# Who makes the low parts of the expert weights: GpSimd's half is given to VectorE

## The chip, the cores and the metric

One Trainium2 chip, all 8 cores. Each core computes 128 of the 1024 output rows and reads everything else for itself; the cores exchange nothing. The metric is device time in microseconds of the slowest core. Matrix inputs are float32.

## The reference, cut to what matters

One layer: a gated DeltaNet branch and a sliding-window attention branch, merged and added to x, then a PEER feed-forward with 16384 experts, then a norm. The change lies in PEER:

```
q = (xb @ w_q).reshape(128, HEADS, 2, D_HALF)
s = einsum('thpd,hpnd->thpn', q, sub_keys)      # 8 heads, 2 halves, 128 keys
sv, si = top_k(s, 16)
cand = sv[:, :, 0, :, None] + sv[:, :, 1, None, :]
cv, ci = top_k(cand.reshape(128, HEADS, 256), 16)
e = i1 * 128 + i2                               # which experts
gate = softmax(cv)
act = gelu(einsum('thkd,td->thk', u_emb[e], xb))
out = einsum('thk,thkd->td', gate * act, v_emb[e])
```

## The kernel before, in words

PEER is computed densely: for its 128 tokens each core multiplies with all 16384 rows of u (activations) and then with all of v, both of 64 MB, and a dense matrix of gates, zero where an expert was not chosen, picks the right ones. Everything of the program before that (the two branches, the output projection, the norm, the queries and the scores) is left untouched and ends about 499 us into the profiled execution.

**Units.** u and v come from HBM in 128 units each of 128 partitions x 1024 float32 (512 KB). A unit is loaded by SyncE into a slot (`raw`, 14 slots; five more that hold the gates' small tiles at first, free once the early gate products are done; three more once u is through). To multiply in one pass without losing precision each unit is split in two: `high`, a rounded copy by ScalarE into one of five buffers (line 1210), and `low`, the unit minus its high part, written over the raw unit. TensorE then runs `exact3` for each half of a unit: three matmuls of 512 columns, high x high, high x low, low x high (lines 561 to 563), six to a unit. After the last of them the slot and the high buffer are free: SyncE may load the unit that is next in that slot (line 443), ScalarE may copy the high part of the unit five further on.

**Who makes the low parts.** `on_vector(n)`: even units are VectorE's (`lows`, line 1568), odd ones GpSimd's (`part_low`, line 535). TensorE waits for either by `part_ready`.

**The order on VectorE is written out by hand.** While u units 0 to 63 pass, VectorE also finds the top 16 (`top16`, `choose`, lines 1594 to 1643); `lows(1)` after each group of eight searches keeps units coming. Then TensorE turns the picks (line 948), and 32 gate steps follow, one for each four tokens and one u unit (64 to 95): VectorE writes a set of one-hots (`hots`, one instruction at line 1655, four at 1659, two sets deep), TensorE multiplies them into dense gates (`gates`, line 661), ScalarE copies these out, once for the experts to come (line 1235, into `W`) and once into a small tile (line 1234, two deep), and GpSimd multiplies the small tile into the 16 groups of activations already in `W` (`gate_early`, line 543). The 32nd such product (`gate_mul`) frees the five slots and lets the weights of v be made. VectorE multiplies the later activations in itself (`gate_late`, line 1674). In the v part VectorE also makes `wtlo`, the low part of the gated activations, one 128x512 piece to four units (line 1677); `wthi` is ScalarE's.

**Constants.** UNITS = 256, HIGHS = 5, AHEAD = 8 (units that the high parts run ahead), EARLY = 16, G_STEPS = 32.

Of the kernel before, what the change touches and what calls it, by code (L numbers as in the profile page):

```python
# [13 lines left out]
P = 128  # L14
D = 1024
T = 1024
DC = D // P
# [12 lines left out]
NK = 128  # L30
# [4 lines left out]
EARLY = 16  # L35
MID = 8
U_UNITS = 4 * U_GROUPS
UNITS = U_UNITS + NK
# [3 lines left out]
HIGHS = 5  # L42
AHEAD = HIGHS + 3
HOT_SETS = 2
SQ_RING = 4
G_STEPS = P // 4
BIG = 1.0e30
LOWEST = -3.0e38
BATCHES = [(0, 1, 2), (3, 4, 5), (6, 7)]
# [5 lines left out]
F32 = mybir.dt.float32  # L55
F32R = mybir.dt.float32r
U32 = mybir.dt.uint32
ALU = mybir.AluOpType
# [44 lines left out]
def block_kernel(nc, a, out):  # L103
# [4 lines left out]
    def at(name, shape, kb, dtype=F32):  # L108
        size = 4 * int(np.prod(shape[1:]))
        off = base + int(kb * KB)  # L110
        assert off % 4 == 0 and off + size <= limit, (name, off + size - limit)
        return nc.alloc_sbuf_tensor_at(name, list(shape), dtype, offset=off)

    ctx = ExitStack()
    with ctx:
        def sem(name):
            return ctx.enter_context(nc.semaphore(name))

        ps = ctx.enter_context(nc.psum_tensor("ps", [P, 8, 512], F32))
# [27 lines left out]
        O = 11.4375  # L147
# [75 lines left out]
        wq = [at("wq0", [P, 4, 2 * D], O + 32), at("wq1", [P, 4, 2 * D], O + 96)]  # L223
        qT2 = at("qT2", [P, 16, P], O + 160.125)
        subk = at("subk", [P, 16, P], O + 168.125)
        h2T = at("h2T", [P, DC, P], O + 176.125)
        x2 = at("x2", [P, D], O + 184.125)
        x2sq = at("x2sq", [P, D], O + 180.125)

# [1 line left out]
        W = at("W", [P, NK, P], O)  # L231
# [5 lines left out]
        high_part = at("high_part", [P, HIGHS, 2, HALF], O + 108, F32R)  # L237
# [58 lines left out]
        wo_mm, x2_done, rs2_ready, h2_done, h2_mm, h2_copied, h2_lo = [sem(n) for n in (  # L296
            "wo_mm", "x2_done", "rs2_ready", "h2_done", "h2_mm", "h2_copied", "h2_lo")]
        q_mm, q_copied, s_mm, s_copied = sem("q_mm"), sem("q_copied"), sem("s_mm"), sem("s_copied")
        part_high, low_dve, low_pool, slot_used = sem("part_high"), sem("low_dve"), sem("low_pool"), sem("slot_used")
        gelu_done, at_mm, at_copied, w_done = sem("gelu_done"), sem("at_mm"), sem("at_copied"), sem("w_done")  # L300
        cv_ready, cv_exp, pick_done, pick_mm, rT_done = [sem(n) for n in ("cv_ready", "cv_exp", "pick_done", "pick_mm", "rT_done")]
        hot_ready, gate_mm, gate_mul, gate_copy = sem("hot_ready"), sem("gate_mm"), sem("gate_mul"), sem("gate_copy")
# [48 lines left out]
        def raw_of(n):  # L351
            return raw[slot[n]][:]

        def low_of(n):
            return low_part[slot[n]][:]

        def high_of(n):
            return high_part[:, n % HIGHS]

        def on_vector(n):  # L360
            return n % 2 == 0


        @block.sync
# [105 lines left out]
        def _(pool):  # L470
# [36 lines left out]
            for b, tiles in enumerate(BATCHES):  # L507
# [11 lines left out]
                for s in range(2, LEVELS):  # L519
# [10 lines left out]
                            pool.tensor_tensor(kd[t][:], ktok[t][:], over_n(ekd, t), ALU.mult).then_inc(kb_ready, 1)  # L530
                    if tiles == BATCHES[-1] and s in (2, 4):
                        mod_diag(s // 2 - 1)
            def part_low(n):
                pool.wait_ge(part_high, n + 1)
                pool.tensor_tensor(low_of(n), raw_of(n), high_of(n).bitcast(F32), ALU.subtract).then_inc(low_pool, 1)  # L535

            def gate_early(j):

                pool.wait_ge(gate_copy, j + 1)
                if j == 0:  # L540
                    pool.wait_ge(at_copied, EARLY)
                x = W[:, 0:4 * EARLY, 4 * j:4 * j + 4].rearrange("p e t -> p t e")
                pool.tensor_tensor(x, x, gate[j % 2][:, :, 0:4 * EARLY], ALU.mult).then_inc(gate_mul, 1)  # L543
            for n in range(UNITS):
                if not on_vector(n):
                    part_low(n)
                j = n - AHEAD - 4 * (EARLY - 1)
                if 0 <= j < G_STEPS:
                    gate_early(j)


        @block.tensor
        def _(pe):
# [342 lines left out]


            def part_ready(n):
                if on_vector(n):
                    pe.wait_ge(low_dve, sum(on_vector(i) for i in range(n + 1)))  # L900
                else:
                    pe.wait_ge(low_pool, sum(not on_vector(i) for i in range(n + 1)))

            def gates(j):

# [7 lines left out]
            def u_group(g):  # L913
                bank = 4 + g % 2
                if g >= 2:
                    pe.wait_ge(gelu_done, g - 1)
                else:
                    pe.wait_ge(q_copied, 4)
                for n in range(4 * g, 4 * g + 4):
                    part_ready(n)  # L920
                    for i in range(2):
                        k = 2 * (n % 4) + i
                        mm = exact3(ps[:, bank, :], h2hi[:, k], h2lo[:, k], high_of(n)[:, i], low_of(n)[:, i],
                                    k == 0, k == DC - 1)
                    mm.then_inc(slot_used, 1)
                    if EARLY <= g < EARLY + MID:
                        gates(n - 4 * EARLY)
# [31 lines left out]
            for i2 in range(NK):  # L959
                g, n = i2 // 4, U_UNITS + i2  # L960
                if i2 % 4 == 0:
                    pe.wait_ge(wt_lo, g + 1)
                part_ready(n)
                for half in range(2):
                    mm = exact3(ps[:, 2 + half, :], wthi[:, g % 3, i2 % 4], wtlo[:, g % 3, i2 % 4],
                                high_of(n)[:, half], low_of(n)[:, half], i2 == 0, i2 == NK - 1)
                mm.then_inc(slot_used, 1)
                if i2 == 1:
                    act_turn(U_GROUPS - 1)
# [3 lines left out]
        def _(act):  # L973
# [230 lines left out]
                act.activation(h2hi[:, ks], h2T[:, ks], ACT.Copy).then_inc(h2_copied, 1)  # L1204

            def high(n):
                act.wait_ge(slot_in[slot[n]], 16 * loads[n])
                if n >= HIGHS:
                    act.wait_ge(slot_used, n - HIGHS + 1)
                act.activation(high_of(n).rearrange("p a n -> p (a n)"), raw_of(n).rearrange("p a n -> p (a n)"), ACT.Copy).then_inc(part_high, 1)  # L1210

            def gelu(g):
# [61 lines left out]
        def _(dve):  # L1274
# [286 lines left out]
            def lows(n):  # L1561

                for _ in range(n):
                    while not on_vector(done[0]):
                        done[0] += 1
                    i = done[0]
                    dve.wait_ge(part_high, i + 1)
                    dve.tensor_tensor(low_of(i), raw_of(i), high_of(i).bitcast(F32), ALU.subtract).then_inc(low_dve, 1)  # L1568
                    done[0] += 1

            def lows_to(unit):
                while done[0] < unit:
                    if on_vector(done[0]):
                        lows(1)
                    else:
                        done[0] += 1
# [8 lines left out]
            def top16(m, vals, idx, src, tmp):  # L1585
                def each(f):
                    for j in range(m):
                        op = f(j)
                        if j % 8 == 7 and j < m - 1:
                            lows(1)  # L1590
                    me.mark(op)
                    lows(1)
                    me.wait()
                each(lambda j: dve.max(vals[:, j, 0:8], src[:, j]))
                each(lambda j: dve.max_index(idx[:, j, 0:8], vals[:, j, 0:8], src[:, j]))
                each(lambda j: dve.match_replace(tmp[:, j], vals[:, j, 0:8], src[:, j], LOWEST))
                each(lambda j: dve.max(vals[:, j, 8:16], tmp[:, j]))
                each(lambda j: dve.max_index(idx[:, j, 8:16], vals[:, j, 8:16], tmp[:, j]))
# [7 lines left out]
            cand2 = sc2[:].rearrange("p (h two) n -> p h (two n)", two=2)  # L1606
            me.mark(dve.tensor_tensor(cand.rearrange("p h (a b) -> p h a b", b=TOPK), sv4[:, :, 0, :].unsqueeze(3).to_broadcast(shape),
                                      sv4[:, :, 1, :].unsqueeze(2).to_broadcast(shape), ALU.add))
            lows(2)
# [6 lines left out]
            lows(1)  # L1616
# [4 lines left out]
            lows(1)  # L1621

            def choose(which, keys):

                me.mark(dve.tensor_tensor(eqa[:], cabf[:, which].rearrange("p (h k) -> p h k", h=PH).unsqueeze(3).to_broadcast(shape),
                                          iota[:, 0:TOPK].unsqueeze(1).unsqueeze(1).to_broadcast(shape), ALU.is_equal))
                lows(1)
                me.wait()
                me.mark(dve.tensor_tensor(eqa[:], eqa[:], keys.unsqueeze(2).to_broadcast(shape), ALU.mult))
                lows(1)  # L1630
                me.wait()
                me.mark(dve.tensor_reduce(pick[:, which].rearrange("p (h k) -> p h k", h=PH), eqa[:], AX.X, ALU.add))
                lows(1)
                me.wait()
            for which in range(2):
                choose(which, sif4[:, :, which, :])
            lows_to(4 * (EARLY - 5))
            dve.wait_ge(cv_exp, 1)
            me.mark(dve.tensor_reduce(gsum[:, 1], cv[:], AX.X, ALU.add))
            me.wait()  # L1640
# [21 lines left out]
            hots(0)  # L1662
            lows_to(4 * (EARLY - 1) + AHEAD)
            hots(1)
            for j in range(G_STEPS):
                lows_to(4 * (EARLY - 1) + AHEAD + j + 1)
                if j + 2 < G_STEPS:
                    hots(j + 2)

            def gate_late(i):  # L1670

# [115 lines left out]
```

## Time and profile before

| | |
|---|---|
| median of 3 runs | 1064.2 us (1054.63 to 1095.11) |
| profiled execution | 1063.06 us |
| its slowest core (core 1), first to last instruction | 1061.3 us |
| spans of the eight cores | 1042.3 to 1061.3 us |
| TensorE busy (matmul) | 892.6 us, 84% |
| VectorE busy | 782.2 us, 74% |
| GpSimd busy | 556.2 us, 52% |
| ScalarE busy | 527.9 us, 50% |
| HBM read | 203.53 MB |

PE is TensorE, PEld its weight load, DVE VectorE, ACT ScalarE, POOL GpSimd, SP SyncE (SPq its queue of DMA issues). L1568 is line 1568 of the kernel. Busy time is the union of an engine's instructions; matmuls are pipelined and their ends are modelled, so a matmul's own duration is longer than the step from one start to the next. Stretches are given in us from the span's start.

### The profile page before, as it was taken

Reading aid. Unit: us, or ns where it says so; the run is one execution under the profiler, and the core shown is the slowest. Engines: PE = TensorE matmul, PEld = TensorE weight load, DVE = VectorE, ACT = ScalarE, POOL = GpSimd, SP = SyncE. Lnnn points to the kernel's source line nnn. Section 1 sums busy time; section 2 is a strip of 40 time slices with the busy share of each in tenths; the row PEclk is TensorE's granted clock in tenths of the full one; section 3 lists DMA queues with packets and bytes.
Section 4 is the critical chain, followed back from the end, with each engine's and each line's share of the span. In section 5 each row is a group of like instructions: output and inputs, shape, how many; then the busy total and the mean of one; then the engine's idle time right before and its main releaser. Section 6 shows DMA issues by size and latency. Waiting matters only on the chain.

```text
span 1061.3 us, 12024 instructions; the slowest of 8 cores (1042.3 to 1061.3 us)
## 1 busy us (share of the span) xinstructions
PE 892.6 (84%) x4489; PEld 707.1 (67%) x4489; DVE 782.2 (74%) x964; ACT 527.9 (50%) x813; POOL 556.2 (52%) x256
## 2 busy tenths in 40 slices
PE   6099999988989898989997987776998868778884
PEld 2087878568979886489875775665876646556563
DVE  2897755059668633104998999999799969779996
ACT  4145113845544233033764765555775646556663
POOL 0260000079096360003988776566996858668883
PEclk9599999999999899878887889888999989989998
DMA  8920169022626341983996874444799999989940
GB/s 264 321 87 1 66 210 297 23 62 80 178 62 176 102 159 62 338 276 115 313 308 211 255 245 141 136 126 153 228 323 318 243 223 287 236 279 313 295 185 21
DMA packets 62958, 204.85 MB, mean 193 GB/s; under 512 B 5298, under 2 KB 10034, under 8 KB 61748
## 3 DMA queue, kind: packets, MB, share of 16 engines
q1 hardware_dynamic: 62900, 204.08, 62.9%
q8 instruction: 36, 0.59, 0.2%
q14 instruction: 22, 0.18, 0.1%
HBM read 203.53 MB, written 0.52 MB: 192 GB/s over the span
## 4 chain that ended last, share of the span: by engine, by line
DVE 46%; PE 36%; DMA 10%; ACT 4%; POOL 2%; issue 1%; SPq 0%; DVEq 0%; ACTq 0%
DVE low_part L1568 19%; PE ps L661 10%; DVE hot L1659 8%; DMA raw<-in_v 6%; DVE wtlo L1677 6%; PE ps L561 5%; PE ps L562 4%; PE ps L563 4%; PE ps L667 3%; PE ps L873 3%; DMA ada<-in_adaT 3%; DVE hot L1655 2%; DMA XH<-in_adaT 1%; DVE XH L1280 1%; PE ps L859 1%
## 5 line engine op out<-in xcount | busy, mean ns | idle before, releaser
L535 POOL TENSOR_TENSOR low_part<-raw,high_part 128x1024 fp32r<-128x1024 f32 x128 | 380.6, 2983 | 191.4 <-ACT high_part L1210 191.2
L1210 ACT ACTIVATE high_part<-raw 128x1024 fp32r<-128x1024 f32 x256 | 269.8, 1059 | 160.2 <-PE ps L563 102.9
L1568 DVE TENSOR_TENSOR low_part<-raw,high_part 128x1024 fp32r<-128x1024 f32 x128 | 266.5, 2104 | 48.5 <-ACT high_part L1210 48.4
L561 PE MATMUL ps<-high_part,wthi 128*128 128x512 f32 x256 | 109.8, 429 | 51.3 <-DVE low_part L1568 48.3
L561 PE MATMUL ps<-high_part,h2hi 128*128 128x512 f32 x256 | 115.2, 450 | 9.9 <-POOL low_part L535 4.9
L563 PE MATMUL ps<-high_part,h2lo 128*128 128x512 f32 x256 | 109.2, 427 | 0.0
L562 PE MATMUL ps<-low_part,h2hi 128*128 128x512 f32 x256 | 109.0, 426 | 0.0
L561 PEld LDWEIGHTS ps<-high_part,wthi 128*128 128x128 f32 x256 | 50.3, 196 | 82.7 <-issue 49.7
L562 PE MATMUL ps<-low_part,wthi 128*128 128x512 f32 x256 | 104.1, 407 | 0.0
L563 PE MATMUL ps<-high_part,wtlo 128*128 128x512 f32 x256 | 104.1, 407 | 0.0
L1659 DVE TENSOR_SCALAR hot<-iota,rT 128x128 f32<-128x128 f32 x128 | 88.8, 753 | 0.0
L1677 DVE TENSOR_TENSOR wtlo<-W,wthi 128x512 fp32r<-128x512 f32 x32 | 80.4, 2515 | 3.6 <-ACT wthi L1244 3.6
L501 POOL TENSOR_TENSOR gm<-keep,small 128x512 f32<-128x512 f32 x8 | 8.1, 1046 | 139.7 <-PE ps L667 139.7
L561 PE MATMUL ps<-hhi,whi 128*128 128x512 f32 x128 | 51.7, 404 | 29.4 <-DVE hlo L1308 29.4
L515 POOL TENSOR_TENSOR lowa<-L,masks 128x512 f32<-128x512 f32 x32 | 45.2, 1433 | 55.1 <-DVE L L1493 51.7
L561 PEld LDWEIGHTS ps<-high_part,h2hi 128*128 128x128 f32 x256 | 54.5, 213 | 25.4 <-POOL low_part L535 7.8
L661 PE MATMUL ps<-hot 128*128 128x128 f32 x256 | 42.2, 317 | 32.8 <-DVE hot L1659 32.8
L661 PEld LDWEIGHTS ps<-hot 128*128 128x128 f32 x256 | 39.2, 227 | 41.4 <-DVE hot L1659 39.6
L543 POOL TENSOR_TENSOR W<-W,gate 128x256 f32<-128x256 f32 x32 | 40.0, 1249 | 45.5 <-ACT W L1235 45.5
L563 PEld LDWEIGHTS ps<-high_part,h2lo 128*128 128x128 f32 x256 | 53.8, 210 | 11.9
L562 PEld LDWEIGHTS ps<-low_part,h2hi 128*128 128x128 f32 x256 | 54.0, 211 | 8.7
L563 PEld LDWEIGHTS ps<-high_part,wtlo 128*128 128x128 f32 x256 | 50.4, 197 | 12.0
(301 smaller groups left out, 1696.9 us busy)
## 6 DMA issues: line engine op xcount, KB each, us to landing
raw<-in_u SPq DMA_DIRECT2D x128, 512.0 KB, 6.5
raw<-in_v SPq DMA_DIRECT2D x128, 512.0 KB, 21.4
XH<-in_adaT SPq DMA_DIRECT2D x32, 512.0 KB, 5.2
wg<-in_w_own SPq DMA_DIRECT2D x4, 2048.0 KB, 11.9
wq<-in_w_q SPq DMA_DIRECT2D x2, 4096.0 KB, 35.9
ada<-in_adaT SPq DMA_DIRECT2D x3, 2048.0 KB, 22.6
XH<-in_xT SPq DMA_DIRECT2D x2, 2048.0 KB, 14.1
wraw<-in_w_kv SPq DMA_DIRECT2D x4, 1024.0 KB, 17.6
```

What stands on the lines that cost most here:

```text
L515: pool.tensor_tensor(low[s % 2][w][:], L[w][:], over_h(level[s]), ALU.mult).then_inc(low_ready, 1)
L535: pool.tensor_tensor(low_of(n), raw_of(n), high_of(n).bitcast(F32), ALU.subtract).then_inc(low_pool, 1)
L543: pool.tensor_tensor(x, x, gate[j % 2][:, :, 0:4 * EARLY], ALU.mult).then_inc(gate_mul, 1)
L561: pe.matmul(o, wh, xh, start=start, stop=False)
L562: pe.matmul(o, wh, xl, start=False, stop=False)
L563: return pe.matmul(o, wl, xh, start=False, stop=stop)
L661: return pe.matmul(o, lhsT, rhs, start=True, stop=True)
L667: mm = pe.matmul(ps[:, bank, :], XH[:, k, o0:T], w[:, :, k, :], start=(k == 0), stop=(k == DC - 1))
L1210: act.activation(high_of(n).rearrange("p a n -> p (a n)"), raw_of(n).rearrange("p a n -> p (a n)"), ACT.Copy).then_inc(part_high, 1)
L1568: dve.tensor_tensor(low_of(i), raw_of(i), high_of(i).bitcast(F32), ALU.subtract).then_inc(low_dve, 1)
L1659: e = dve.tensor_scalar(hot[:, j % HOT_SETS, 1, t], iota[:], rT[:, 1, n:n + 1], rT[:, 2, n:n + 1], ALU.is_equal, ALU.mult)
L1677: dve.tensor_tensor(wtlo[:, g % 3], W[:, 4 * g:4 * g + 4], wthi[:, g % 3].bitcast(F32), ALU.subtract).then_inc(wt_lo, 1)
```

## The change

All units are now split by VectorE. GpSimd's loop over the units is deleted, and with it its semaphore `low_pool`; its other part, the product `gate_early`, becomes a function of VectorE's program, called for step j - 1 behind the one-hots of step j + 2. Each place that made one low part makes two (`lows(1)` becomes `lows(2)`, one `lows(2)` becomes `lows(3)`), and one limit of `lows_to` moves by three units. `is_split`, `split_count` and the list NATIVE allow for units that are multiplied without a split; the list is empty, so every unit is split, `split_count(n)` is n, and the `else` branches of TensorE are never built. `h2T` moves onto the masks.

```
@@ constants, buffers
+NATIVE = ()
-        h2T = at("h2T", [P, DC, P], O + 176.125)
+        h2T = at("h2T", [P, DC, P], 1)
@@ which units
-        def on_vector(n):
-            return n % 2 == 0
+        def is_split(n):
+            return n not in NATIVE
@@ GpSimd
-            def part_low(n):
-                pool.wait_ge(part_high, n + 1)
-                pool.tensor_tensor(low_of(n), raw_of(n), high_of(n).bitcast(F32), ALU.subtract).then_inc(low_pool, 1)
-            def gate_early(j):
-                pool.wait_ge(gate_copy, j + 1)
...
-            for n in range(UNITS):
-                if not on_vector(n):
-                    part_low(n)
-                j = n - AHEAD - 4 * (EARLY - 1)
-                if 0 <= j < G_STEPS:
-                    gate_early(j)
@@ TensorE
             def part_ready(n):
-                if on_vector(n):
-                    pe.wait_ge(low_dve, sum(on_vector(i) for i in range(n + 1)))
+                if is_split(n):
+                    pe.wait_ge(low_dve, split_count(n + 1))
                 else:
-                    pe.wait_ge(low_pool, sum(not on_vector(i) for i in range(n + 1)))
+                    pe.wait_ge(slot_in[slot[n]], 16 * loads[n])
@@ VectorE, top16 (and likewise in choose and between the steps)
                         if j % 8 == 7 and j < m - 1:
-                            lows(1)
+                            lows(2)
                     me.mark(op)
-                    lows(1)
+                    lows(2)
...
-            lows_to(4 * (EARLY - 5))
+            lows_to(4 * (EARLY - 5) + 3)
@@ VectorE, gate steps
+            def gate_early(j):
+
+                dve.wait_ge(gate_copy, j + 1)
+                if j == 0:
+                    dve.wait_ge(at_copied, EARLY)
+                x = W[:, 0:4 * EARLY, 4 * j:4 * j + 4].rearrange("p e t -> p t e")
+                dve.tensor_tensor(x, x, gate[j % 2][:, :, 0:4 * EARLY], ALU.mult).then_inc(gate_mul, 1)
             for j in range(G_STEPS):
                 lows_to(4 * (EARLY - 1) + AHEAD + j + 1)
                 if j + 2 < G_STEPS:
                     hots(j + 2)
+                if j:
+                    gate_early(j - 1)
+            gate_early(G_STEPS - 1)
```

## Rows read from the trace of the kernel before

**Rows 1.** The page: TensorE's granted clock, tenths, in 40 slices

```profile
PEclk9599999999999899878887889888999989989998
```

**Rows 2.** Window: us, busy (count) PE, PEld, DVE, ACT, POOL, then PEclk, DMA share, GB/s

```profile
499.10:616.40 117.30, 107.52 (x421) 86.30 (x420) 111.13 (x240) 80.56 (x92) 97.97 (x30) 0.79 0.86 268
```

**Rows 3.** Groups of VectorE, 499.1 to 616.4: busy us, mean ns | idle before

```profile
L1568 DVE TENSOR_TENSOR low_part<-raw,high_part 128x1024 fp32r<-128x1024 f32 x30 | 53.3, 1788 | 5.9 <-ACT high_part L1210 5.8
L1629 DVE TENSOR_TENSOR eqa<-eqa,sif 128x2048 f32<-128x2048 f32 x2 | 6.8, 3377 | 0.0
...
L1601 DVE CAST sif<-si 128x256 f32<-128x256 uint32 x1 | 2.5, 2479 | 0.0
...
L1607 DVE TENSOR_TENSOR sc<-sv 128x2048 f32<-128x2048 f32 x1 | 2.3, 2279 | 0.0
...
L1643 DVE TENSOR_TENSOR pick<-cv,gsum 128x128 f32<-128x128 f32 x1 | 1.9, 1922 | 0.0
...
L1618 DVE CAST cabf<-cab 128x256 f32<-128x256 uint32 x1 | 0.3, 280 | 0.0
```

**Rows 4.** Chain of waits from 520 us: start us, us, what

```profile
543.12 2.62 DVE cv L1594 x8
```

**Rows 5.** Chain of waits, 600 to 650

```profile
605.13 0.26 PE ps L562
...
641.21 0.60 DVE hot L1655
641.81 1.03 DVE hot L1659 x4
642.84 1.13 DVE low_part L1568
...
644.58 4.32 DVE hot L1659 x4
```

**Rows 6.** Groups by form, whole span

```profile
L1210 ACT ACTIVATE high_part<-raw 128x1024 fp32r<-128x1024 f32 x256 | 269.8, 1059 | 160.2 <-PE ps L563 102.9 <-DMA raw<-in_v 42.4 <-PE ps L873 14.7
...
L543 POOL TENSOR_TENSOR W<-W,gate 128x256 f32<-128x256 f32 x32 | 40.0, 1249 | 45.5 <-ACT W L1235 45.5
...
L1235 ACT ACTIVATE W<-ps 128x256 f32<-128x256 f32 x32 | 20.2, 632 | 0.0
...
L1504 DVE TENSOR_TENSOR XT<-XT,ps 128x256 f32<-128x256 f32 x48 | 19.3, 418 | 43.3 <-PE ps L661 43.3
```

**Rows 7.** Chain of waits, 735 to 760: one gate step's matmuls

```profile
745.13 0.91 PE ps L661 x8
```

**Rows 8.** Windows from the first load behind the gates on, columns as in rows 2

```profile
748.70:1029.00 280.30, 231.91 (x941) 173.93 (x939) 254.56 (x119) 172.80 (x187) 216.04 (x74) 0.96 0.94 276
...
820.00:940.00 120.00, 93.26 (x351) 68.69 (x349) 98.68 (x44) 65.48 (x71) 79.52 (x29) 0.93 0.95 246
940.00:1000.00 60.00, 48.62 (x191) 35.58 (x189) 58.55 (x25) 39.93 (x44) 50.62 (x18) 0.97 0.98 309
```

**Rows 9.** Loads: issue ns min/median/max, first and last start; last row: us to landing

```profile
L443 SPq DMA_DIRECT2D raw<-in_u x33: 327/328/328, 620.5 to 738.3; - x33
...
L443 SPq DMA_DIRECT2D raw<-in_u x1: 327/327/327, 748.7 to 748.7; - x1
...
L443 SPq DMA_DIRECT2D raw<-in_v x127: 327/1325/10040, 767.6 to 1011.8; - x127
...
DMA to landing us min/median/max: 13.5/21.4/35.3
```

**Rows 10.** The last two loads, as in rows 9

```profile
L443 SPq DMA_DIRECT2D raw<-in_v x2: 432/743/1054, 1011.8 to 1012.9; - x2
...
DMA to landing us min/median/max: 15.6/15.7/15.7
```

**Rows 11.** Chain of waits, 1012 to 1061: the last expert matmul

```profile
1049.90 0.24 PE ps L563
```

**Rows 12.** Instructions of tile wthi: duration ns min/median/max, first and last start

```profile
L1677 DVE TENSOR_TENSOR wtlo<-W,wthi x32: 678/2882/2897, 794.5 to 1039.7; 128x512 fp32r<-128x512 f32 x32
```

More of the change, by code:

```diff
@@ L298, in block_kernel @@
         q_mm, q_copied, s_mm, s_copied = sem("q_mm"), sem("q_copied"), sem("s_mm"), sem("s_copied")
-        part_high, low_dve, low_pool, slot_used = sem("part_high"), sem("low_dve"), sem("low_pool"), sem("slot_used")
+        part_high, low_dve, slot_used = sem("part_high"), sem("low_dve"), sem("slot_used")
         gelu_done, at_mm, at_copied, w_done = sem("gelu_done"), sem("at_mm"), sem("at_copied"), sem("w_done")
@@ L355, in low_of, with split_count @@
             return low_part[slot[n]][:]
+        def is_split(n):
+            return n not in NATIVE
+        def split_count(n):
+            return sum(is_split(i) for i in range(n))
+        split_units = [n for n in range(UNITS) if is_split(n)]
         def high_of(n):
-            return high_part[:, n % HIGHS]
-        def on_vector(n):
-            return n % 2 == 0
+            return high_part[:, split_count(n) % HIGHS]
         @block.sync
@@ L532, in _ @@
                         mod_diag(s // 2 - 1)
-            def part_low(n):
-                pool.wait_ge(part_high, n + 1)
-                pool.tensor_tensor(low_of(n), raw_of(n), high_of(n).bitcast(F32), ALU.subtract).then_inc(low_pool, 1)
-            def gate_early(j):
-                pool.wait_ge(gate_copy, j + 1)
[L540 to L543, printed above, removed]
-            for n in range(UNITS):
-                if not on_vector(n):
-                    part_low(n)
-                j = n - AHEAD - 4 * (EARLY - 1)
-                if 0 <= j < G_STEPS:
-                    gate_early(j)
         @block.tensor
@@ L922, in u_group @@
                         k = 2 * (n % 4) + i
-                        mm = exact3(ps[:, bank, :], h2hi[:, k], h2lo[:, k], high_of(n)[:, i], low_of(n)[:, i],
-                                    k == 0, k == DC - 1)
+                        if is_split(n):
+                            mm = exact3(ps[:, bank, :], h2hi[:, k], h2lo[:, k], high_of(n)[:, i], low_of(n)[:, i],
+                                        k == 0, k == DC - 1)
+                        else:
+                            mm = pe.matmul(ps[:, bank, :], h2T[:, k], raw_of(n)[:, i], start=(k == 0), stop=(k == DC - 1))
                     mm.then_inc(slot_used, 1)
@@ L964, in _ @@
                 for half in range(2):
-                    mm = exact3(ps[:, 2 + half, :], wthi[:, g % 3, i2 % 4], wtlo[:, g % 3, i2 % 4],
-                                high_of(n)[:, half], low_of(n)[:, half], i2 == 0, i2 == NK - 1)
+                    if is_split(n):
+                        mm = exact3(ps[:, 2 + half, :], wthi[:, g % 3, i2 % 4], wtlo[:, g % 3, i2 % 4],
+                                    high_of(n)[:, half], low_of(n)[:, half], i2 == 0, i2 == NK - 1)
+                    else:
+                        mm = pe.matmul(ps[:, 2 + half, :], W[:, i2], raw_of(n)[:, half], start=(i2 == 0), stop=(i2 == NK - 1))
                 mm.then_inc(slot_used, 1)
@@ L1206, in high @@
             def high(n):
+                if not is_split(n):
+                    return
                 act.wait_ge(slot_in[slot[n]], 16 * loads[n])
-                if n >= HIGHS:
-                    act.wait_ge(slot_used, n - HIGHS + 1)
+                if split_count(n) >= HIGHS:
+                    act.wait_ge(slot_used, split_units[split_count(n) - HIGHS] + 1)
                 act.activation(high_of(n).rearrange("p a n -> p (a n)"), raw_of(n).rearrange("p a n -> p (a n)"), ACT.Copy).then_inc(part_high, 1)
@@ L1563, in lows @@
                 for _ in range(n):
-                    while not on_vector(done[0]):
+                    while not is_split(done[0]):
                         done[0] += 1
                     i = done[0]
-                    dve.wait_ge(part_high, i + 1)
+                    dve.wait_ge(part_high, split_count(i + 1))
                     dve.tensor_tensor(low_of(i), raw_of(i), high_of(i).bitcast(F32), ALU.subtract).then_inc(low_dve, 1)
@@ L1572, in lows_to @@
                 while done[0] < unit:
-                    if on_vector(done[0]):
+                    if is_split(done[0]):
                         lows(1)
@@ L1608, in _ @@
                                       sv4[:, :, 1, :].unsqueeze(2).to_broadcast(shape), ALU.add))
-            lows(2)
+            lows(3)
             me.wait()
@@ L1615, in _ @@
             me.mark(dve.tensor_copy(gsum[:, 0], cv[:, :, 0]))
-            lows(1)
+            lows(2)
             me.wait()
@@ L1620, in _ @@
             me.wait()
-            lows(1)
+            lows(2)
             def choose(which, keys):
@@ L1626, in choose @@
                                           iota[:, 0:TOPK].unsqueeze(1).unsqueeze(1).to_broadcast(shape), ALU.is_equal))
-                lows(1)
+                lows(2)
                 me.wait()
                 me.mark(dve.tensor_tensor(eqa[:], eqa[:], keys.unsqueeze(2).to_broadcast(shape), ALU.mult))
-                lows(1)
+                lows(2)
                 me.wait()
                 me.mark(dve.tensor_reduce(pick[:, which].rearrange("p (h k) -> p h k", h=PH), eqa[:], AX.X, ALU.add))
-                lows(1)
+                lows(2)
                 me.wait()
```

## The prediction

> **What bounds the kernel now.** I read the page's slices first, then windows, then the chain of waits stretch by stretch, then the DMA rows. All numbers are core 1's, the slowest (span 1061.3 us). The expert phase is four stretches with four different limits, so one share of busy time says nothing.
>
> *Top-k stretch, 499.1 to 616.4.* VectorE is busy 111.1 of 117.3 us and TensorE 107.5 at a granted clock of 0.79 [rows 2]: both near full. One unit is six matmuls of 0.26 us, 1.6 us [rows 5].
>
> *Gate stretch, 616.4 to 741.1.* The chain runs on VectorE alone, without a gap, with a period of 7.68 us for two gate steps: 0.60 + 1.03 (a set of one-hots), 1.13 (a low part), 0.60 + 4.32 (the next set) [rows 5]. Equal work takes 1.03 or 4.32 us: the long one falls on a GpSimd instruction. A low part on VectorE takes 1.13 us here, and 1.79 us on average in the top-k stretch [rows 3, 5].
>
> *Load stretch, 748.7 to 1028.6.* In the gate stretch a load is issued in 0.33 us; for the v units the median issue takes 1.3 us and the longest 10 us, and landing 21 us [rows 9]. So the issue itself is blocked by a full queue; the DMA share is 0.95 to 0.98 at rates between 246 and 309 GB/s [rows 8]. VectorE stands in the chain here too, but the transfers are the bound: faster engines cannot make data land sooner.
>
> *Tail.* The last load lands at 1012.9 + 15.7 = 1028.6 [rows 10]; the last expert matmul ends at 1050.1 [rows 11]. These 21.5 us are data landed but not yet worked off, at VectorE's contended pace.
>
> **The change, part by part.**
>
> *The 128 low parts of GpSimd go to VectorE.* The price of one is 1.13 us, from a row in which GpSimd stands still or does not collide; the upper bound is the contended mean of 1.79 us [rows 3, 5]. I take 1.13, because nothing runs on GpSimd any more.
>
> *Top-k stretch.* VectorE's own work is 111.1 - 53.3 = 57.8 us [rows 2, 3]. Part of it is collision: two products of 2048 elements average 3.4 us where another of that size takes 2.3 (2.2 us in all), a cast takes 2.5 us where an equal one takes 0.3, and the last product, of 128 elements, 1.9, for which I take 0.3 too [rows 3]. Without these 6.0 us, 51.8 are left. The 60 low parts of units 4 to 63 cost 67.8. The last eleven also wait for ScalarE's copies, which wait for TensorE: some 2 us. Sum 121.6 against 117.3: **+4 us**. The low parts now come two at a time behind each group of eight searches, 2.6 + 2.3 = 4.9 us for two units in the second search [rows 4], where TensorE needs 3.2; it falls back there and not at the start, and its gaps of 1.7 us lie inside the sum.
>
> *Gate stretch.* Per step: one set of one-hots 0.60 + 1.03, one low part 1.13, and the moved product. This was a GpSimd instruction of 1.25 us [rows 6]; on VectorE no row has it. Nearest is the update of XT, also 128x256, at 0.42 us [rows 6]; lower bound 0.3, upper bound GpSimd's 1.25. I take 0.42. It issues one instruction and a new wait, for ScalarE's gate copy. Behind that wait stand the next low part and the next set of one-hots, and TensorE waits for both; but the copy asked for is that of the step before, whose one-hots were written two steps earlier, so it is there. Step: 3.18 us. With four low parts ahead, 4.5 us, and 64 waits of about 0.04 us, 2.6 us: 32 x 3.18 + 7.1 = 108.9. TensorE needs 1.4 + 0.9 = 2.3 us a step [rows 7, 11]; ScalarE a copy of 1.06, one of 0.63 [rows 6] and one more of about that length, also 2.3. The last product ends at 616.4 + 4.3 + 108.9 = 729.6 and the loads for the five slots behind the gates, whose wait is on that product, start there instead of at 748.7 [rows 9]: **-19 us**, the +4 included.
>
> *Load stretch.* The same 77 MB behind a full queue at the same mean of 276 GB/s take the same 280 us [rows 8]. VectorE needs 4 x 1.13 + 0.68 = 5.2 us for four v units instead of 7.3 [rows 5, 12], 1.3 us a unit where a unit of 512 KB lands each 1.9: the gain is hidden, **0 us**. The cover is the DMA rate; next late are TensorE at 1.4 us a unit and ScalarE at 1.2.
>
> *Tail.* What remains after the last landing is a copy 1.06 [rows 6], a low part 1.13, six matmuls 1.4 and one or two units queued in front: 6 us instead of 21.5, **-15 us**.
>
> *GpSimd's last work in this phase goes.* Its queue holds nothing else, no DMA either. *h2T moves to another address*: it now lies on the masks, last read long before it is written; no wait, 0 us. *The branches for units without a split* are never taken, since the list is empty: 0 us.
>
> Sum: 1061.3 - 19 - 15 = 1027, with the 1.8 us around the span 1029. That execution took 1063.1 against a median of 1064.2, so on the median's footing **1030 us**.
>
> **The rivals.**
>
> *A. The transfers go faster too.* The rate is not constant: 246 GB/s in one stretch, 309 in another [rows 8]. If the slow stretch comes of something that the change removes, 77.4 MB at 309 take 250 instead of 280 us: **1000 us**. For: the slow part has no visible cause. Against: the queue was full in it, whatever the engines did. The Trainium skill (HBM Reference, "Specifications (TRN2)") gives each of two streaming cores about 358 GB/s; by it the load stretch would take 216 us and the whole 966. No stretch of rows 8 reaches that, the trace disagrees. Chance 0.12.
>
> *B. The gate stretch keeps its length.* Four engines hand each step on (one-hots, matmuls, copy, product), and the product now holds up the next one-hots. If product and wait together cost 1.1 us rather than 0.42, the step is back at 3.84 us and only the tail is gained: **1050 us**. For: waits for gate matmuls stand all over this stretch. Against: two sets and two gate tiles give a slack of one full step. Chance 0.14.
>
> *C. The granted clock stays low.* It was 0.79, between its two levels, in the dense top-k stretch and rose in the gate stretch, when TensorE idled [rows 1, 2]. With denser gates it may stay. A step then needs 2.8 us of TensorE, still under 3.18, and a v unit 1.6, still under 1.9; the last u units, paced by TensorE and loads together, lose some 6 us and the tail 1: **1038 us**. The Trainium skill (TensorE: Matmul & The Clock Gate, "Part 1: The HAM clock gate") has a peak-current limiter that takes a die to 13/16 while three or more cores run dense matmuls. The digits of 8 in rows 1 agree for the first half of the phase; the 9s behind it, with TensorE as busy, do not. Chance 0.08.
>
> *D. Slower.* VectorE becomes the bound everywhere, because its low part does not fall to 1.13 us (if what slows it were the landing transfers or ScalarE on the same tiles). It decides from 1.7 us on: (4 x 1.7 + 0.68) / 4 passes the 1.9 us of a landing. At the 1.79 us of rows 3 the top-k stretch gets 40 us and the gate stretch 24 us longer than in my sum, and a v unit costs 1.96 us, 10 us more in all: **1100 us**. Against: in rows 5 a low part takes 1.13 us while loads land and ScalarE works. Chance 0.04.
>
> *E. Nothing of it happens*, because GpSimd keeps its work: the diff removes its loop, chance 0.01, 1064 us.
>
> **How the numbers follow.** My forecast, 1030, gets 0.61. Its unknown costs: the product on VectorE between 0.3 and 1.25 us (-4 to +27), the tail between 4 and 15 us, the load rate by a few per cent of 280 us. A range from **996 to 1054** takes in the centres of A, B and C and most of the forecast's bounds; it leaves out D, the page's 966 and the far ends of the others, together 2 in 10. What a measurement can tell from no change is 2%, so 1043 and 1085. Faster: 0.61 x 0.93 + 0.12 + 0.07 = 0.76. Slower: D, 0.04. Same: the rest, 0.20.
>
> **What would show it.** In the changed profile: GpSimd idle from about 480 on; all low parts near 1.2 us, and no 4.3 us one-hots; the gate steps 3.2 us apart; the first load behind the gates about 19 us earlier; issue times in the v units again over 1 us and the load stretch again near 280 us; 4 to 8 us from the last landing to the last matmul; VectorE idle in the v units, where it was full. I am wrong if the loads' stretch shrinks or stretches by over 10 us, if the product costs more than 0.6 us, or if the top-k stretch grows by more than 10 us.

## The result and the profile after

The change is faster: the median of ten runs is 1036.4 us (1033.5 to 1045.8) against 1059.1 us of ten runs of the kernel before (1053.1 to 1095.1). The ratio is 0.979, with a 95% interval of 0.975 to 0.983: clear of noise, though whether it is a full 2% is not settled by this chip alone. On another chip the same two kernels gave 0.971 (0.966 to 0.976). Forecast were 1030 us and a ratio of 0.968. In some executions of any kernel the cores of one die run longer at a lower granted clock (the one of 1095.1 us is such); the ratios, and the medians of the experiments below, leave these out.

The profiled execution of the changed kernel took 1026.2 us, span 1024.4 on its slowest core (core 5). That is shorter than every other run of it, by up to 20 us, so I read mechanisms and single instructions from it, and sizes from the runs.

The page of the changed kernel, part 1: busy us, share of the span, instructions.

```profile
PE 882.7 (86%) x4489; PEld 693.6 (68%) x4489; DVE 719.5 (70%) x1124; ACT 528.8 (52%) x813; POOL 136.8 (13%) x96
```

VectorE has 160 instructions more than before (128 low parts, 32 products) and is busy 63 us less. GpSimd keeps only its work of the earlier phases.

The three stretches of the changed kernel's core 5, columns as in [rows 2]: top-k, gates, and from the first load behind the gates to the last landing.

```profile
501.30:622.70 121.40, 108.77 (x420) 86.22 (x419) 119.63 (x269) 80.69 (x92) 0.00 (x0) 0.79 0.87 260
622.70:737.00 114.30, 91.45 (x497) 71.42 (x496) 113.26 (x230) 74.10 (x114) 0.00 (x0) 0.99 0.58 175
737.00:1008.00 271.00, 238.53 (x985) 179.30 (x984) 212.23 (x203) 180.62 (x194) 0.00 (x0) 0.96 0.95 285
```

Against [rows 2] the top-k stretch has grown from 117.3 to 121.4 us. The gate stretch, 132.3 us from the first one-hots to the last product before (616.4 to 748.7), takes 114.3. The load stretch took 271 us against 280 [rows 8], still at a DMA share of 0.95.

The chain of waits of the changed kernel in the gate stretch (start us, us, what) answers to [rows 5]:

```profile
640.46 0.63 DVE W L1669
641.09 1.12 DVE low_part L1565
642.21 0.60 DVE hot L1652
642.81 1.03 DVE hot L1656 x4
643.84 0.63 DVE W L1669
```

One step is 0.63 + 1.12 + 0.60 + 1.03 = 3.38 us, each step like the next. The 4.32 us set of one-hots is gone. Where those 3.3 us came from is seen in the kernel before, GpSimd's timeline at the same place (start us, us, instruction, idle before):

```profile
643.68 1.70 POOL L543 TENSOR_TENSOR W<-W,gate 128x256 f32<-128x256 f32 x1 [2.81 <-ACT W L1235]
645.33 2.36 POOL L535 TENSOR_TENSOR low_part<-raw,high_part 128x1024 fp32r<-128x1024 f32 x1
647.65 0.91 POOL L543 TENSOR_TENSOR W<-W,gate 128x256 f32<-128x256 f32 x1
```

The second and third together last 3.2 us, and VectorE's four one-hots take 4.32 us from 644.58 on [rows 5], 3.3 more than the other set of the pair: it looks as if VectorE stood still while GpSimd worked, which `pool_busy` below tests. It does not hold for every instruction of VectorE. The eight searches of [rows 4], 2.62 us from 543.12 on, ran beside this low part of GpSimd's:

```profile
543.02 2.38 POOL L535 TENSOR_TENSOR low_part<-raw,high_part 128x1024 fp32r<-128x1024 f32 x1 [0.98 <-ACT high_part L1210]
```

Their mean is 404 ns in the kernel before and 406 ns in the changed one, so these searches lost nothing.

The loads of v in the changed kernel, issue ns min/median/max, and us to landing, answer to [rows 9]:

```profile
L449 SPq DMA_DIRECT2D raw<-in_v x122: 428/1314/10890, 769.2 to 991.7; - x122
...
DMA to landing us min/median/max: 16.3/20.7/35.1
```

They are as slow to issue and to land as before: the queue is full. What is waited for has shifted, though. For ScalarE (waits of the whole span: us, times, longest):

```profile
ACT high_part L1207 <- DMA raw<-in_v: 79.7, 98, 9.5
```

Before this was 42.4 us [rows 6]. The chain of waits by engine, share of the whole span, first the kernel before, then the changed one:

```profile
DVE 46%; PE 36%; DMA 10%; ACT 4%; POOL 2%; issue 1%; SPq 0%; DVEq 0%; ACTq 0%
PE 41%; DVE 31%; DMA 21%; ACT 4%; issue 1%; POOL 1%; SPq 1%; DVEq 0%; ACTq 0%
```

In the load stretch alone (from 770 us to the last landing) the loads of v make 24% of the chain before and 73% after; the low parts and `wtlo` on VectorE make 66% before and 6% after. The last unit is worked off 5.2 us after it lands at 1008.0; before it was 21.5 us on core 1 [rows 10, 11], and 16.2 us as the mean of the eight cores (13.8 to 21.5).

### The profile page after: what moved, and what is told of

It is laid out like the page before. It is cut to its first block, busy times and chain, and to the rows that moved or that the text cites. A ratio compares the mean times of both kernels' runs of the same rounds, so it can differ in the third digit from the quotient of the medians.

```text
span 1024.4 us, 12024 instructions; the slowest of 8 cores (1000.6 to 1024.4 us)
## 1 busy us (share of the span) xinstructions
PE 882.7 (86%) x4489; PEld 693.6 (68%) x4489; DVE 719.5 (70%) x1124; ACT 528.8 (52%) x813; POOL 136.8 (13%) x96
## 4 chain that ended last, share of the span: by engine, by line
PE 41%; DVE 31%; DMA 21%; ACT 4%; issue 1%; POOL 1%; SPq 1%; DVEq 0%; ACTq 0%
DMA raw<-in_v 17%; PE ps L650 10%; DVE low_part L1565 10%; PE ps L550 6%; PE ps L551 5%; PE ps L552 5%; PE ps L862 3%; PE ps L656 3%; DVE hot L1656 3%; DMA ada<-in_adaT 3%; DVE hot L1652 2%; DVE W L1669 2%; PE ps L848 2%; DVE XH L1277 1%; PE ps L817 1%
## 5 line engine op out<-in xcount | busy, mean ns | idle before, releaser
L1565 DVE TENSOR_TENSOR low_part<-raw,high_part 128x1024 fp32r<-128x1024 f32 x256 | 307.3, 1220 | 76.6 <-ACT high_part L1207 74.1
L552 PE MATMUL ps<-high_part,h2lo 128*128 128x512 f32 x256 | 106.5, 416 | 0.0
L551 PE MATMUL ps<-low_part,h2hi 128*128 128x512 f32 x256 | 106.4, 416 | 0.0
L650 PE MATMUL ps<-hot 128*128 128x128 f32 x256 | 36.7, 286 | 22.7 <-DVE hot L1656 22.7
L551 PEld LDWEIGHTS ps<-low_part,wthi 128*128 128x128 f32 x256 | 49.9, 195 | 8.6
L650 PEld LDWEIGHTS ps<-hot 128*128 128x128 f32 x256 | 31.3, 191 | 35.1 <-DVE hot L1656 34.7
L1277 DVE CUSTOM_DVE_ANT_0 XH<-XH,silcb 128x1024 f32<-128x1024 f32 x32 | 49.3, 1571 | 5.1 <-DMA XH<-in_adaT 5.0
L650 PE MATMUL ps<-t,X 128*128 128x128 f32 x384 | 49.3, 283 | 2.8 <-ACT t L1152 2.8
L551 PE MATMUL ps<-hlo,whi 128*128 128x512 f32 x128 | 51.0, 398 | 0.0
L552 PE MATMUL ps<-hhi,wlo 128*128 128x512 f32 x128 | 50.8, 396 | 0.0
```

The lines of the kernel that those rows point to most:

```text
L650: return pe.matmul(o, lhsT, rhs, start=True, stop=True)
L1277: dve.tensor_tensor_reduce(slab, slab, c, 1.0, 0.0, ALU.mult, ALU.add, modc[:, b:b + 1]).then_inc(ada_dot, 1)
```

## The experiments

Beside each kernel stands what was put down ahead of its run. "Before" is timed on the same chip in each group. Three stretches are compared throughout: first one-hots to last product (gates), first load behind the gates to last landing (loads), last landing to last expert matmul (tail). Means are over the eight cores of the profiled execution, from the same rows of each core. Before: 132.1, 275.1, 16.2; changed: 114.2, 267.0, 5.1; changed, on the other chip: 114.0, 266.3, 4.7.

### The two halves of the change alone

`u_after_v_before` is the changed kernel with this:

```
+        def on_pool(n):
+            return n >= U_UNITS and n % 2 == 1
...
+            for n in range(UNITS):
+                if on_pool(n):
+                    part_low(n)
...
```

`part_low` is GpSimd's, as in the kernel before.

> The changed kernel, with the odd units of v alone given back to GpSimd. Theory 1 (the gain has two parts, 14 us before the loads take over and 11 us in the tail, and the load stretch is set by the transfers): the first load behind the gates starts as in the changed kernel, the load stretch keeps its 265 to 280 us, and from the last landing to the last matmul it takes 14 to 20 us again; time 1047 us, 11 more than changed. Theory 2 (in the v part VectorE's pace set the time, as its place in the chain of waits says): the load stretch itself gets longer by 8 us or more as well, 1055 us.

Measured: 1047.1 us, the median of two runs and too few for an interval, against 1058.3; gates 114.3, loads 280.9, tail 13.5.

`u_before_v_after` has `return n < U_UNITS and n % 2 == 1` instead, GpSimd's `gate_early` and `lows(1)` as before.

> The counterpart: units of u and the early gate products as before (GpSimd takes half), units of v by VectorE alone. Theory 1: loads behind the gates start as before (746 us), the tail takes 5 us; time 1048 us, some 11 less than before. Theory 2: most of the gain is here, 1040 us or less, with a load stretch 8 us or more shorter than before's 275.

Measured: 1047.0 us, ratio 0.987 (0.982 to 0.993); gates 131.8, loads 271.8, tail 5.0.

So the gain has two parts of about equal size, some 11 us each: for the u part (two runs only) and for the v part (8 to 19 us by the interval). The times are those of theory 1. The stretches are not cleanly those of either theory. With GpSimd back in the v part the load stretch is 14 us longer than in the changed kernel, as theory 2 asked; with VectorE alone there it is only 3 us shorter than in the kernel before, as theory 1 had it. Loads and tail together are 294.4 us in the first of these kernels and 276.8 in the second. The layout experiment below tells why.

### Is it GpSimd's work as such that slows VectorE?

`pool_busy`: the changed kernel, with GpSimd doing work for nobody:

```
...
+            for n in range(UNITS):
+                if n % 2 == 1:
+                    pool.wait_ge(part_high, n + 1)
+                    pool.wait_ge(pool_self, n // 2)
+                    pool.tensor_tensor(h2T[:], h2T[:], h2T[:], ALU.subtract).then_inc(pool_self, 1)
```

> The changed kernel plus useless work on GpSimd: for each odd unit a 128x1024 subtraction on a tile that nobody needs, released with that unit's high part as its low part was before. Nobody waits for it. Theory 1 (the two engines shut each other out while one of them works): VectorE's low parts average 1.7 us or more again, a gate step takes 4.5 us instead of 3.4, the top-k stretch grows by 30 us; time 1090 us or more. Rival (VectorE was slow because of hand-offs between the engines, ScalarE or the landing loads, not because GpSimd worked): low parts stay at 1.2 us and the time at 1036 us.

Measured: 1136.3 us, ratio 1.071 (1.065 to 1.078); gates 144.1, which is 4.5 us a step, loads 291.6, tail 40.3; the top-k stretch is 25 us longer than in the changed kernel. Groups of VectorE, whole span (busy us, mean ns):

```profile
L1572 DVE TENSOR_TENSOR low_part<-raw,high_part 128x1024 fp32r<-128x1024 f32 x256 | 416.2, 1673 | 15.4 <-ACT high_part L1214 15.4
```

The changed kernel has 307.3 us there, 1220 ns each. VectorE and GpSimd in one pair of gate steps, timelines of `pool_busy`:

```profile
692.29 0.67 DVE L1659 TENSOR_TENSOR hot<-iota,rT 128x512 f32<-128x512 f32 x1
692.89 2.72 DVE L1663 TENSOR_SCALAR hot<-iota,rT 128x128 f32<-128x128 f32 x4
...
697.29 0.68 DVE L1659 TENSOR_TENSOR hot<-iota,rT 128x512 f32<-128x512 f32 x1
697.89 1.10 DVE L1663 TENSOR_SCALAR hot<-iota,rT 128x128 f32<-128x128 f32 x4
```

```profile
693.39 1.89 POOL L545 TENSOR_TENSOR h2T<-h2T 128x1024 f32<-128x1024 f32 x1 [6.51 <-ACT high_part L1214]
```

Nobody waits for this subtraction and its data are shared with nobody, yet the one-hots beside it take 2.72 us instead of 1.10, 1.62 more for 1.89 us of GpSimd. The rival (hand-offs, ScalarE, loads) falls: it had low parts of 1.2 us. Theory 1 is right in kind, with low parts and top-k stretch a little under the 1.7 and 30 us that it named. This run is also close to what rival D of the prediction would have been: at a low part of 1.67 us VectorE alone cannot keep up, and the tail is 40 us.

The Trainium skill (SBUF — State Buffer, "Terms") says that VectorE and GpSimd arbitrate for a shared port pair, held for the full instruction, with the loser blocked. These rows agree for the one-hots (a tensor with column scalars) and the low parts (two tensors); the searches above were not blocked.

### The early gate product by itself

`gate_on_pool` gives only `gate_early` back to GpSimd, as it was.

> The changed kernel with only the early gate products back on GpSimd, all low parts on VectorE. Theory 1 (exclusion): the product's 0.65 us leaves VectorE, but GpSimd shuts it out for about as long or longer; a gate step takes 3.3 to 3.8 us, time 1036 to 1048 us. Rival (a short product of 256 elements collides little): a step takes 2.75 us, the stretch 20 us less, 1016 us.

Measured: ratio to before 0.975 (0.968 to 0.983), 1019.2 us (1017.9 to 1029.2) against 1051.7; gates 115.9. Timelines of VectorE, then of GpSimd, in one step:

```profile
662.26 1.81 DVE L1676 TENSOR_SCALAR hot<-iota,rT 128x128 f32<-128x128 f32 x4
```

```profile
663.05 0.94 POOL L552 TENSOR_TENSOR W<-W,gate 128x256 f32<-128x256 f32 x1 [2.53 <-ACT W L1252]
```

GpSimd's 0.94 us cost VectorE 0.7, more than the 0.63 that VectorE takes for the same product itself. A step is 3.47 us in its chain of waits against 3.38, where the rival had 2.75. All eight cores of this execution had a granted clock of 0.97 in the top-k stretch; the two cores of the changed kernel that had it too took 113.4 us for the gates. So where the product runs matters by 2.5 us of 113; the low parts are what the change is about. The time of 1019 us lies near the rival's, but the kernel before is 7 us faster on this chip, and the changed kernel was not run beside it here.

`product_turned` changes the order of the elements:

```
-                x = W[:, 0:4 * EARLY, 4 * j:4 * j + 4].rearrange("p e t -> p t e")
-                dve.tensor_tensor(x, x, gate[j % 2][:, :, 0:4 * EARLY], ALU.mult).then_inc(gate_mul, 1)
+                x = W[:, 0:4 * EARLY, 4 * j:4 * j + 4]
+                dve.tensor_tensor(x, x, gate[j % 2][:, :, 0:4 * EARLY].rearrange("p t e -> p e t"), ALU.mult).then_inc(gate_mul, 1)
```

> The changed kernel with the early gate product's elements in another order: the four tokens innermost (contiguous in W, strided in the gate tile) instead of the 64 experts (512 bytes apart in W). In the changed kernel it took 0.65 us, where 256 elements elsewhere took 0.42. If the stride in W is what costs: 0.45 us or less, 7 us of the gate stretch, 1029 us. If it is the same work in any order: 0.65 us and 1036 us. If the short inner loop costs: 0.7 us or more, 1038 us.

Measured: ratio 0.970 (0.966 to 0.975), gates 110.4. The chain of waits of `product_turned`, for the product:

```profile
663.20 0.51 DVE W L1669
```

0.51 instead of 0.63 us: about half of the gap to the 0.42 that I had taken was the order of the elements, and none of the three marks was met. At the same granted clock the stretch is 3.2 us shorter (113.4 to 110.2, at 0.97), seen in every core's profile; in the time it is no more than the intervals allow.

### The top-k stretch

`topk_split`: `on_pool(n)` is `n < 4 * EARLY and n % 2 == 1`, with `lows(1)` there.

> The changed kernel, but in the top-k stretch (units 0 to 63) GpSimd makes the odd low parts, and VectorE one at a place, as before; from unit 64 on VectorE is alone. Theory 1: the top-k stretch goes back from 121 to 117 us and the rest stays, 1032 us. Rival (the change made the top-k stretch longer only because TensorE ran at another clock): 121 us again, 1036 us.

Measured: 1017.0 us against 1051.7, ratio 0.964 (0.960 to 0.968); the stretch takes 119.5 us as the mean, but 117.2 on cores 6 and 7, 118.2 to 121.4 on the others. Neither expectation holds as written: at the lower granted clock (0.79) the four cores average 117.9 us, against 121.5 in the changed kernel, and at the higher one (0.94) the other four average 121.0, against 119.5. More on this is in the last section. The ratio, lower than the changed kernel's 0.971 on the other chip, was not measured beside it on one chip, and I do not read a gain from it.

### What bounds the v part: the layout of v

`v_contig` moves no instruction. v is laid out in HBM unit by unit, so that the 128 rows of a load lie 4 KB apart instead of 512 KB:

```
-                    src = a["v"][:, n - U_UNITS].rearrange("p (a n) -> p a n", a=2)
+                    src = a["v"][n - U_UNITS].rearrange("p (a n) -> p a n", a=2)
...
-        "v": peer_v[0].reshape(NK, NK, D),
+        "v": peer_v[0].reshape(NK, NK, D).transpose(1, 0, 2),
```

> The changed kernel with v laid out in HBM unit by unit, so that the 128 rows of a load lie 4 KB apart instead of 512 KB. It moves the same bytes. Theory 1a (the pitch costs bandwidth, which is why v lands at 277 GB/s and the last u units at 320): v lands at 320 too, the load stretch shrinks from 267 to 240 us, time 1010 us. Theory 1b (the two cores of an HBM domain or all eight together are at their limit): no change, 1036 us. Either way the time must follow the load stretch one for one, if the transfers are the bound; if the engines are, nothing moves even when loads land earlier.

Measured: 995.5 us, ratio 0.940 (0.932 to 0.947); loads 238.7, tail 4.7. The load stretch is 28 us shorter than in the changed kernel, as theory 1a had it; the time fell by more, 41 us between medians. Of the 13 us between the two, 10 are explained: the profiled execution of the changed kernel was that much shorter than its median. `v_contig_before` is the kernel before with the same two lines.

> The kernel before (GpSimd makes half of the low parts) with v laid out unit by unit. Theory 1 (in the kernel before two limits lay close together in the v part: the transfers at 1.9 us a unit and VectorE shut out by GpSimd at 7.3 us for four units, 1.82 us each): with the transfers at 1.6 us a unit the engines take over, loads wait for slots, the load stretch shrinks by 8 to 15 us and the tail grows: 1047 us, a gain of 11 where the changed kernel gained 40. Rival (the layout is worth the same in both): 28 to 40 us, 1025 us.

Measured: 1053.3 us, ratio 1.000 (0.997 to 1.003); loads 252.0, tail 34.3. The engines took over and the tail grew, as theory 1 had it, but of the 23 us by which the load stretch shrank the tail took back 18 and the time shows nothing of the rest, where a gain of 11 us was forecast. The load stretches of the two on their slowest cores, `v_contig` first:

```profile
733.20:975.10 241.90, 233.45 (x986) 173.66 (x986) 212.05 (x202) 181.22 (x195) 0.00 (x0) 1.00 0.98 319
```

```profile
754.70:1005.90 251.20, 214.60 (x896) 159.78 (x895) 246.61 (x114) 164.02 (x178) 206.16 (x70) 0.99 0.92 307
```

and the issue of their loads of v from 800 us on, in the same order:

```profile
L449 SPq DMA_DIRECT2D raw<-in_v x95: 433/1292/4335, 799.5 to 948.6; - x95
...
DMA to landing us min/median/max: 17.6/19.0/21.9
```

```profile
L443 SPq DMA_DIRECT2D raw<-in_v x107: 327/328/3817, 798.9 to 988.7; - x107
...
DMA to landing us min/median/max: 3.9/6.1/18.4
```

The same layout is worth 3 to 4% with VectorE alone (0.940 against 0.979, and on the other chip, with the product turned too, 0.940 against 0.971) and nothing in the kernel before. With VectorE alone the queue stays full (median issue 1.3 us) and the transfers, now at 319 GB/s, set the time. With GpSimd's half, loads issue freely in 0.33 us and land in 6 us, and the chain of waits is VectorE's all through:

```profile
899.60 2.81 DVE wtlo L1677
902.42 4.47 DVE low_part L1568 x2
906.89 2.81 DVE wtlo L1677
```

That is 7.3 us for four units. Once loads run ahead, all that the slots hold stands landed at the end, hence the tail of 34 us: by these rows an estimated 19 units at 1.8 us.

The Trainium skill (DMA: Bandwidth & Descriptors, "Latency and other measured facts") reports 207 GB/s for copies between HBM tensors whose rows lie 512 KiB apart, where 214 is the full rate, and more loss at wider pitches. Here the direction agrees and the size is larger: 285 GB/s in the changed kernel's load stretch against 319, in loads with all eight cores reading.

`contig_u_before_v_after` adds one edit to `v_contig_before`: no unit of v on GpSimd.

> The kernel before in the u part (GpSimd takes half of the low parts and the early products), VectorE alone in the v part, and v laid out unit by unit. It is the kernel before with the layout, which gained nothing (ratio 0.9996), plus one edit: the 64 odd low parts of v. Theory (in the kernel before the engines needed 286 us from the first load behind the gates to the last matmul whatever the transfers did): with the engines freed the layout is worth its full 28 us; load stretch 240 us, tail 5 us, time 1013 to 1020 us, ratio 0.965. Rival (the layout's worth hangs on the u part, through the loads' start): ratio 0.985 or more.

Measured: 1011.2 us, ratio 0.962 (0.958 to 0.966); loads 241.8, tail 4.8, as the theory had it. The 64 odd low parts of v on GpSimd are what kept the layout from being worth anything.

`after_again` is the changed kernel, for a comparison on one chip, and `contig_turned` is `v_contig` with the product turned.

> The changed kernel once more, unaltered, beside the two below on one chip, so that they are compared with it and not only with the kernel before. Ratio to before 0.975 to 0.983 as first measured.

> The changed kernel with v laid out unit by unit and the early gate product turned. The two gains lie in different stretches (load stretch 28 us shorter, gate stretch 4 us shorter) and should add: 993 us, ratio to before 0.935. Rival (the product's 4 us only let the loads start earlier and the transfers take them back): as with the layout alone, 0.9395.

Measured: `after_again` 1023.0 us, ratio 0.971 (0.966 to 0.976), which is lower than expected; `contig_turned` 987.6 us, ratio 0.940 (0.935 to 0.945), beside 1052.8 us of the kernel before. It beats both kernels and is the fastest version run, 35 us below the changed kernel. Its gates take 110.2 us and its loads 241.6. Whether the turned product's 4 us add to the layout's gain stays open: 0.9403 and 0.9395 come from two chips.

## Why the prediction came out as it did, point by point

**Direction and the main mechanism, GpSimd's work holding up VectorE: right.** The time fell clear of noise, by 2.1% and 2.9% on two chips where 3.2% was forecast. GpSimd stands still, low parts take 1.12 us in the chain (1.22 us as instructions), issue times in v stay above 1 us, VectorE idles in the v units (busy 212 of 271 us, before 255 of 280 [rows 8]).

**Top-k stretch, +4 us: right, in part by luck.** It grew by 4.1 us on the profiled slowest cores. Its 60 low parts cost 70.2 us where 67.8 were set:

```profile
L1565 DVE TENSOR_TENSOR low_part<-raw,high_part 128x1024 fp32r<-128x1024 f32 x60 | 70.2, 1210 | 1.6 <-ACT high_part L1207 1.6
```

and the pair of products at L1626, 6.8 us in [rows 3], takes 4.5. VectorE's other work is 119.6 - 70.2 = 49.4 us where 51.8 were set, so two errors of 2.4 us cancel. And the growth goes with TensorE's clock: the two cores at 0.97 took 119.5 us, the six at the lower clock 121.5; see the last section.

**Gate stretch, the product at 0.42 us: mis-sized.** It takes 0.63 us in the chain, 0.73 as an instruction:

```profile
L1669 DVE TENSOR_TENSOR W<-W,gate 128x256 f32<-128x256 f32 x32 | 23.1, 726 | 0.0
```

32 x 0.21 = 6.7 us more. Of the 2.6 us that I had priced for waits VectorE stood idle 1.0, so the stretch took 114.3 instead of 108.9 us. I had set 0.6 us as the mark beyond which I would be wrong, and it is just beyond. The row I took as nearest, the update of XT, has the same number of elements but not their order; `product_turned` gives back 0.12 of the 0.21 us. Rival B's hand-offs did not come: the chain shown has no gap.

**The first load behind the gates, -19 us: -16.** It starts at 731.8 us as the mean of the eight cores, against 747.6; 1.8 of this is an earlier start of the whole phase in that execution, so 14 belong to the change.

**Load stretch, 0 us: the step whose reasoning failed.** The queue was full in the kernel before, as I had read. From this I took the transfers as the only bound and the engines' gain there as hidden. But from the first load behind the gates to the last matmul the kernel before needs 291.3 us with the old layout and still 286.3 with loads that could land sooner (`v_contig_before`), while the transfers' own limit is 272 us, the changed kernel's loads and tail. So VectorE, held up by GpSimd, bound the v part, with the transfers 14 us behind, and what looked like a separate tail of 16 us was the sign of it. The stretch itself shrank by 8 us as the mean of the cores (275.1 to 267.0), just inside the 10 us that I had set as a mark. With the tail that makes -19 us where -15 were forecast: a near sum out of a wrong account, and luck to that extent.

**Tail, -15 us: mis-sized.** From 16.2 to 5.1 us as means, -11. I had taken the 21.5 us of core 1, the largest of the eight; 6 us were forecast for what is left and 5 came. The lesson is in the choice of core: the slowest core of one execution is slowest in part by chance, and the next execution has another.

**Sum.** Forecast -34. With the product at its true price (+5 in the stretch) and the tail at the mean of the cores (+4) it would have been -25; measured were -23 on the first chip and -30 on the second. That leaves out the 8 us of the load stretch. With them the stretches of the two profiled executions add up to -35, the change of the mean span (1049.9 to 1014.9 us), but the changed kernel's profiled execution was 10 us shorter than its median. The forecast came within 6 us because errors of both signs met.

**Rivals.** A, transfers faster: the change hardly does it (276 to 285 GB/s), a new layout does, and it gives what A had priced, about 1000 us. C, the clock stays low: it stayed at 0.79 in the top-k stretch and rose to 0.99 in the gates, no further cost. D, slower: not seen, and made by hand in `pool_busy`.

## What to carry to other kernels

Before giving GpSimd half of VectorE's streaming work, look at which instructions of VectorE fall beside GpSimd's. Here one-hots lost 0.7 us beside 0.94 us of GpSimd and 1.62 us beside 1.89, low parts averaged 1.67 us instead of 1.22, and the searches lost nothing. Half of the low parts moved over at 2.4 us instead of 1.1 each made the whole slower, and giving them back was worth 2 to 3%. A full DMA queue shows that transfers are a limit, not that they are the only one: look at how much has landed and is not worked off, and test by making the transfers faster. When an engine is freed behind a transfer limit, look at that limit next; here a layout worth nothing before was worth 3 to 4% after.

## What the runs showed of the hardware that I had not expected

**The granted clock of 0.81 is neither the chip's nor a die's.** In one execution of the changed kernel, window 500 to 600 us on cores 0, 2, 3 and 4, one row each (columns as in [rows 2]):

```profile
500.00:600.00 100.00, 85.58 (x331) 66.04 (x331) 99.97 (x238) 65.02 (x75) 0.00 (x0) 0.81 0.80 255
500.00:600.00 100.00, 78.30 (x333) 59.28 (x332) 99.90 (x218) 63.72 (x75) 0.00 (x0) 0.97 0.78 250
500.00:600.00 100.00, 77.66 (x327) 58.71 (x327) 100.00 (x239) 64.75 (x75) 0.00 (x0) 0.97 0.81 259
500.00:600.00 100.00, 88.41 (x336) 69.31 (x335) 100.00 (x251) 64.89 (x74) 0.00 (x0) 0.79 0.85 259
```

Cores 2 and 3 run at the upper level (2.4 GHz) nearly throughout, cores 0 and 4 at 0.81 of it, doing the same work. In the profiled execution of the kernel before all eight had 0.79. It costs little: with VectorE as the bound the top-k stretch takes 119.5 us at the high clock and 121.5 at the low one, and the gates 113.4 and 114.4. The Trainium skill (TensorE: Matmul & The Clock Gate, "Seeing it yourself") describes a limiter that takes the whole die; this trace does not agree, two cores of a die were spared.

**With GpSimd at work, the cores with the faster TensorE took longer.** In `v_contig_before`, whose top-k stretch is that of the kernel before, cores 2 and 3 at a clock of 0.79 take 117.2 us for it, the six others 120.4 to 121.4 (cores 0 and 4 at 0.94). The low parts on VectorE average 1.79 us on the first and 2.0 on the others. The program is the same on all; a likely reason is that GpSimd's instructions then fall on other places of VectorE's list, but that is not shown. `topk_split` has the same: 117.2 us on cores 6 and 7, at the low clock, and 121.4 on core 3 at the high one. Against such cores at the high clock (120.4 to 121.4 us) the change made the top-k stretch shorter, not longer, so the +4 us hold for the low clock alone.
